# A product-key expert layer without gathers: the whole u and v tables streamed once, gates spread by one-hot products

## The chip, the cores and the metric

The kernel runs on one core of one Trainium2 chip, in one launch. The metric is the device time of that core in microseconds. The profile is of one execution by the hardware profiler; its span goes from the first instruction to the last.

## The reference, cut to what matters

Two blocks are computed in a row on 256 tokens of width 1024, all in float32. The first (convolution, neighbourhood attention, gated delta rule, 32 experts of which each token takes 2) is untouched, and so is the mixer of the second (gated linear attention and block attention). The change is in the last layer, a PEER layer with 8 heads and 128 x 128 = 16384 experts of one u row and one v row each:

```python
def peer_ffn(xn, w_query, subkeys, u_tab, v_tab):
    q = (xt @ w_query).reshape(T, PEER_HEADS, 2, PEER_QDIM // 2)
    s = jnp.einsum('thpd,hpkd->thpk', q, subkeys).astype(jnp.float32)
    sv, si = lax.top_k(s, PEER_TOPK)              # 16 of 128, twice per head
    cand = (sv[:, :, 0, :, None] + sv[:, :, 1, None, :]).reshape(T, PEER_HEADS, 256)
    cand_id = (si[:, :, 0, :, None] * PEER_NKEYS + si[:, :, 1, None, :])...
    top_s, pos = lax.top_k(cand, PEER_TOPK)       # 16 of the 256
    expert = jnp.take_along_axis(cand_id, pos, axis=-1)
    gate = jax.nn.softmax(top_s, axis=-1)
    ...
        ug = u_tab[ec]
        vg = v_tab[ec]
        act = jax.nn.gelu(jnp.einsum('thkd,td->thk', ug, xc), approximate=False)
        w = gc * act
        return jnp.einsum('thk,thkd->td', w, vg)
```

So each of the 256 tokens has 8 x 16 = 128 picks out of 16384 experts.

## The kernel before

The tokens are two tiles (t = 0, 1) of 128 tokens on the 128 partitions. All matrix operands are float32. Five engines run instruction streams of their own, tied by semaphores. The second block is written out by hand as a list of jobs (`block2_jobs`): a job is one PSUM bank filled by TensorE and emptied by ScalarE ("A") or VectorE ("D"), six banks go round, and TensorE waits for a bank's last reader with `btaken`.

Around the change, TensorE's order for t = 1 is: attention scores (`moba_scores`, jobs s10 to s13), the turning of x of tile 0 (`to_features("xT", 0, x)`), query and key scores of head pair 0 (q00, sc00), the turned softmax (`moba_turned(1)`), the values of both attentions, the turned mixer output (yT1), the output projection in two halves (`out_projected(1, n)`, jobs wo10 and wo11), xT1, and then the PEER layer. `query(t, g)` makes the queries of two heads of one token tile: four outputs of eight accumulated products each, 128 x 128 by 128 columns, so 32 matmuls (`features_of`, L1844). `key_scores` (L1999) is four more. Queries q01 to q13 are done inside the stage of the picks, eight products at a time.

The stage of the picks has one step per pick number i of 256 (128 of each tile). For all 128 tokens of the tile:

- GpSimd gathers row `idx` of `peer_uv` (u and v beside each other, 8 KB a token, 1 MB a pick) into one of 18 places (L2346, L2352, L2357);
- VectorE multiplies the u part with the normalized token and sums it (`dot`, L3387);
- ScalarE takes the gelu, multiplies it with the gate, and writes it on a diagonal, `diag` (L1277, L1282, L1288);
- TensorE multiplies that 128 x 128 diagonal with the gathered v, 512 columns at a time, summing in PSUM over the picks of the tile (`values`, L2016). There are 2 x 256 such matmuls, less 2 that VectorE does itself (`SHARED`): 510.

```python
                        for n in range(2 if i < 16 * N_STEP - SHARED else 1):
                            last = pe.matmul(ps[V_BANK[t] + n][:, :], diag[:, i % 4, :], v_row(i)[:, n * 512:(n + 1) * 512],
```

The routing (`route(r, part)`, L3306 to L3380) of the eight pairs of heads is cut in 25 parts that VectorE does between the dots. `result` (L3405) adds the PSUM sums to x, and SyncE writes the output (L907).

In the first layer, `feature_major` (L1351) has the same operands as the new product: a weight tile of 128 x 128 held in TensorE, and hT, 256 tokens wide, streamed through it. A call is 8 products; a job of two calls (`two_chunks`) is 16 matmuls.

Of the kernel before, what the change touches and what calls it, by code (L numbers as in the profile page):

```python
# [19 lines left out]
P = 128  # L20
T = 256
# [273 lines left out]
LATE_QUERIES = ((0, 2), (0, 3), (1, 0), (1, 1), (1, 2), (1, 3))  # L295
STEPS = 8
FIRST = 6


def block2_jobs():  # L300


    def some(eng, *names):
        return [(name, eng) for name in names]

    jobs = some("A", "nT00") + some("D", "nT01") + some("A", "pq0", "pk0") + some("D", "sr0", "gr0", "gqk0")
    jobs += some("A", "nT10") + some("D", "nT11") + some("A", "pv0", "al0", "gvv0") + some("D", "qT0", "kT0")
    jobs += some("A", "ggt0") + some("D", "s00", "s01", "s02", "s03") + some("A", "pq1", "pk1") + some("D", "sr1")
    jobs += some("A", "kst00", "kst01") + some("D", "at00", "at01", "p00") + some("A", "p01") + some("D", "gr1", "gqk1")
    jobs += some("D", "st0", "st1", "o0") + some("A", "pv1", "al1", "go00", "go01", "gvv1", "yT00")  # L310
    jobs += some("D", "yT01", "wo00") + some("A", "qT1", "kT1") + some("D", "wo01", "s10", "s11") + some("A", "xT00")
    jobs += some("D", "xT01", "s12", "s13", "q00") + some("A", "kst10", "kst11")
    jobs += some("D", "sc00", "at10", "at11", "p10") + some("A", "p11") + some("D", "p12") + some("A", "p13", "ggt1")
    jobs += some("D", "st2", "o1") + some("A", "go10", "go11", "yT10") + some("D", "yT11", "wo10", "wo11")
    jobs += some("A", "q01", "sc01", "xT10") + some("D", "xT11")
    for t, g in LATE_QUERIES:
        jobs += some("A", f"q{t}{g}", f"sc{t}{g}")
    return jobs
# [9 lines left out]
V_BANK = (6, 0)  # L328


def uv_plan(n):


    done = {q: FIRST + 2 * (STEPS * j + 4) for j, q in enumerate(LATE_QUERIES)}
    steps = [("q00", (13,)), ("row", (15,)), ("p13", (17,)), ("o1", (16,)), ("go11", (12,)), ("yT10", (14,)),
             ("wo10", (0, 1)), 2, ("wo11", (2, 3)), FIRST]
    for i in range(4):
        steps += [done[(1, i)], (f"q1{i}", (4 + 2 * i, 5 + 2 * i))]
    steps.append(n)
    plan, v = [], 0  # L340
    for step in steps:
        if isinstance(step, int):
            for i in range(v, step):
                if len(plan) < n:
                    plan.append((plan[i][0], None, i + 1))
            v = step
        else:
            plan += [(place, step[0], 0) for place in step[1]]
    assert len(plan) == n
    return plan  # L350


UV_PLACES = 18
APART = 3
SHARED = 2
EARLY = 72


def batches(n):


    return ([(i, 2) for i in range(0, EARLY, 2)] + [(i, BATCH) for i in range(EARLY, n - 24, BATCH)]
            + [(i, 2) for i in range(n - 24, n - 8, 2)] + [(i, 1) for i in range(n - 8, n)])


PICKS = batches(16 * TT * PH)
UV_PLAN = uv_plan(16 * TT * PH)
UV_TURN = [sum(UV_PLAN[m][0] == UV_PLAN[i][0] for m in range(i + 1)) for i in range(len(UV_PLAN))]
# [24 lines left out]
def two_blocks(nc, io):  # L393
    ctx = ExitStack()
    with ctx:
# [114 lines left out]
        def R(*shape):  # L510
# [50 lines left out]
        qp = [[W(9216, 4, P), W(6656, 4, P), W(6656, 4, P), W(6656, 4, P)],  # L561
              [W(7168, 4, P), W(6656, 4, P), W(6656, 4, P), W(6656, 4, P)]]
        nw_score = [nw[:, 512 * i:512 * i + 512].rearrange("p (a b) -> p a b", a=4) for i in range(2)]
        scores = [[W(7168, 4, PK), W(9728, 4, PK), nw_score[0], nw_score[1]],
                  [W(9728, 4, PK), W(7168, 4, PK), nw_score[0], W(6656, 4, PK)]]

        NG = PH // 2
        N_ROUTE, N_STEP = TT * NG, TT * PH
# [10 lines left out]
        e0 = W(11616, 2, 16)  # L579
        e1 = W(11648, 2, 16)  # L580
        gates = W(11680, N_ROUTE, 2, 16)
        idx = W(11936, N_STEP, 16).bitcast(U32)
        dots = W(12192, N_STEP, 16)
        gel = W(12448, N_STEP, 16)
        w_cur = W(12704, N_STEP, 16)
        gsum = W(12960, 2)
        idx_u = W(12964, APART).bitcast(U32)
        idx_v = W(12968, APART).bitcast(U32)
        diag = W(6144, 4, P)
# [132 lines left out]
        in_nw3 = sem("in_nw3")  # L722
        in_nw4 = sem("in_nw4")
# [19 lines left out]
        row_used = sem("row_used")  # L743
# [6 lines left out]
        idx_ready = sem("idx_ready")  # L750
        uv_landed = [sem(f"uv_landed{i}") for i in range(UV_PLACES)]
        v_landed = [sem(f"v_landed{i}") for i in range(APART)]
        dotted = sem("dotted")
        v_free = sem("v_free")
        weighed = sem("weighed")
        gates_ready = sem("gates_ready")
        diag_ready = sem("diag_ready")
# [14 lines left out]
        uv_own = [W(13312, 2 * D), consts[:, C_UINC:C_UINC + 2 * D], W(7680, 2 * D),  # L772
                  mod[:, 0:2, :].rearrange("p a d -> p (a d)"), W(2048, 2 * D), W(4096, 2 * D)]

        def uv_rows(i):

            place = UV_PLAN[i][0]
            if place >= 12:
                return uv_own[place - 12]
            return ring[:, (3 + place // 2) % RING, place % 2 * 2 * D:place % 2 * 2 * D + 2 * D]  # L780

        def u_row(i):

            return uv_rows(i)[:, 0:D]

        def v_row(i):

            return uv_rows(i)[:, D:2 * D]
# [8 lines left out]
        def _(sp):  # L797
# [103 lines left out]
            sp.wait_ge(tok_ready, 3)  # L901
            sp.dma_start(nw[:, :], io["norm2_w"].to_broadcast([P, D])).then_inc(in_nw4, 16)
            out_v = io["out"].rearrange("(a p) d -> p a d", p=P)
            for t in range(TT):
                for turn, n in enumerate((0, 1) if t == 0 else (1, 0)):
                    sp.wait_ge(p_taken, 2 * t + turn + 1)
# [4 lines left out]
        def _(act):  # L911
# [307 lines left out]
            def key_scores(t, g):  # L1219
                act.wait_ge(s2_ready, t + 1)  # L1220
                move(scores[t][g], f"sc{t}{g}", four, scale=rstd[:, 4 + t:5 + t])
# [34 lines left out]
            turned_in(1)  # L1256
            features_in("xT", 0, cols2)
            root(4)
            moba_exps(1)
            states_in(1)  # L1260
# [3 lines left out]
            gla_out(1)  # L1264
            move(hT[:, 0:4, P:T], "yT10", four)

            def exp_gates(gates_of, turn):
                act.wait_ge(e_in, turn)
                act.activation(gates_of, gates_of, ACT.Exp).then_inc(e_act, 1)

            def applied(first, last):
                for b, (i, size) in enumerate(PICKS):
                    if not first <= i < last:
                        continue
                    s, k0 = i // 16, i % 16
                    act.wait_ge(dotted, i + size)
                    act.activation(gel[:, s, k0:k0 + size], dots[:, s, k0:k0 + size], ACT.Gelu).then_inc(weighed, 1)  # L1277
                    if k0 == 0:
                        act.wait_ge(gates_ready, s + 1)
                    act.wait_ge(weighed, i + b + 1)  # L1280
                    for k in range(k0, k0 + size):
                        act.activation(w_cur[:, s, k:k + 1], gel[:, s, k:k + 1], ACT.Copy,  # L1282
                                       scale=gates[:, s // 2, s % 2, k:k + 1]).then_inc(weighed, 1)
                    for k in range(k0, k0 + size):
                        act.wait_ge(weighed, i + k - k0 + b + 2)
                        if i + k - k0 > 3:
                            act.wait_ge(v_free, i + k - k0 - 3)
                        act.activation(diag[:, k % 4, :], ident, ACT.Copy,  # L1288
                                       scale=w_cur[:, s, k:k + 1]).then_inc(diag_ready, 1)
                    if i in (16, 26):  # L1290
                        h = (16, 26).index(i)
                        exp_gates(gates[:, 1, h, :], 3 + h)
                    if i % 32 == 12 and i > 32 and i // 32 + 1 < N_ROUTE:
                        exp_gates(gates[:, i // 32 + 1], i // 32 + 4)

            exp_gates(gates[:, 0, 0, :], 1)
            applied(0, 4)
            exp_gates(gates[:, 0, 1, :], 2)
            applied(4, FIRST)
            root(5)  # L1300
            query(0, 1)
            applied(FIRST, FIRST + 2)
            key_scores(0, 1)
            features_in("xT", 1, cols2)
            at = FIRST + 2
            for j, (t, g) in enumerate(LATE_QUERIES):
                turn = FIRST + 2 * (STEPS * j + 5)
                applied(at, turn)
                query(t, g)
# [2217 lines left out]
```

## Time and profile before

| what | value |
|---|---|
| median of 3 runs | 1497.39 us (1497.29 to 1497.94) |
| the profiled execution: span, first to last instruction | 1496.2 us |
| TensorE busy | 1373.3 us (92%) |
| VectorE busy | 781.1 us (52%) |
| ScalarE busy | 342.0 us (23%) |
| GpSimd busy | 357.0 us (24%) |
| HBM read | 549.16 MB |

The profiler gives the profiled execution no time beside its span; the median of the runs is 1.2 us above it. "Busy" of TensorE is time in which at least one matmul was under way. One operation of the program can leave more than one record in the trace.

### The profile page before, as it was taken

What the parts mean: (1) busy time and instruction counts of PE and PEld (TensorE: products, weight loads), DVE (VectorE), ACT (ScalarE), POOL (GpSimd) and SP (SyncE); (2) the same over time, 40 slices, a digit from 0 to 9 for tenths busy, and PEclk for the clock granted to TensorE, in tenths of its full rate; (3) what the DMA queues carried; (4) which work ended last, traced back from release to release, by engine and by line L of the source; (5) the groups of instructions that cost most, each with busy time, mean ns of one, the idle gap of its engine ahead of it and who ended that gap; (6) DMA issues with size and microseconds to landing.
All of it is one profiled execution on the core that took longest, in us unless ns stands there. A gap on an engine that the chain in (4) does not pass through costs nothing.

```text
span 1496.2 us, 17190 instructions
## 1 busy us (share of the span) xinstructions
PE 1373.3 (92%) x6322; PEld 717.4 (48%) x6322; DVE 781.1 (52%) x1820; ACT 342.0 (23%) x970; POOL 357.0 (24%) x321
## 2 busy tenths in 40 slices
PE   6999999999999999999999999997987777877887
PEld 4886765444444444443566665543543333323332
DVE  2257664332332332233525788757576766667545
ACT  1435312000000000001334434322322231322123
POOL 0005403000000000000000345554554445454450
PEclk9999999999999999999999999999999999999999
DMA  9743789999999999999343699999999999999997
GB/s 382 302 148 131 287 332 347 423 427 426 425 424 426 422 426 427 424 425 427 140 169 113 249 421 421 421 420 421 421 421 421 421 422 421 422 421 422 420 422 301
DMA packets 65444, 551.36 MB, mean 369 GB/s; under 512 B 9264, under 2 KB 9536, under 8 KB 11856
## 3 DMA queue, kind: packets, MB, share of 16 engines
q1 hardware_dynamic: 26944, 278.06, 45.2%
q0 software_dynamic: 38416, 272.17, 44.0%
q8 instruction: 53, 0.87, 0.2%
q14 instruction: 31, 0.25, 0.0%
HBM read 549.16 MB, written 1.05 MB: 368 GB/s over the span
## 4 chain that ended last, share of the span: by engine, by line
PE 65%; DMA 27%; DVE 3%; ACT 2%; POOL 1%; issue 1%; DVEq 0%; POOLq 0%; SPq 0%; ACTq 0%
DMA ring<-peer_uv_d,work 18%; PE ps L2116 14%; PE ps L2016 10%; PE ps L2166 7%; PE ps L1357 6%; DMA work<-peer_uv_d,work 5%; PE ps L1844 4%; PE ps L1351 4%; PE ps L1805 4%; PE ps L2126 3%; DMA work<-expert_w_d 2%; PE ps L1673 2%; PE ps L1587 1%; PE ps L1496 1%; PE ps L1365 1%
## 5 line engine op out<-in xcount | busy, mean ns | idle before, releaser
L2016 PE MATMUL ps<-ring,work 128*128 128x512 f32 x604 | 286.4, 623 | 65.9 <-ACT work L1288 65.0
L3387 DVE CUSTOM_DVE_ANT_0 ring<-ring,work 128x1024 f32<-128x1024 f32 x152 | 186.5, 1227 | 128.8 <-DMA ring<-peer_uv_d,work 128.1
L2016 PEld LDWEIGHTS ps<-ring,work 128*128 128x128 f32 x604 | 116.1, 199 | 223.7 <-issue 133.4
L2346 POOL DMA_INDIRECT ring<-peer_uv_d,work x149 | 171.6, 1152 | 199.2 <-PE ps L2016 163.5
L2116 PE MATMUL ps<-ring,work 128*64 128x512 f32 x704 | 188.6, 592 | 1.1 <-DMA work<-expert_w_d 0.6
L2016 PE MATMUL ps<-work 128*128 128x512 f32 x272 | 125.9, 609 | 17.9 <-ACT work L1288 17.9
L1277 ACT ACTIVATE work<-work 128x2 f32<-128x2 f32 (+2 forms) x92 | 18.8, 204 | 408.4 <-DVE work L3387 408.4
L2116 PEld LDWEIGHTS ps<-ring,work 128*64 128x64 f32 x704 | 61.6, 137 | 100.4 <-issue 100.4
L3387 DVE CUSTOM_DVE_ANT_0 work<-work 128x1024 f32<-128x1024 f32 x68 | 83.2, 1224 | 48.8 <-DMA work<-peer_uv_d,work 48.6
L2318 POOL DMA_DIRECT2D mod<-subkeys_d x1 | 0.5, 548 | 452.2 <-DVEq L2995 452.2
L1130 ACT ACTIVATE work<-ps 128x512 f32<-128x512 f32 x16 | 9.6, 597 | 429.2 <-PE ps L2116 429.2
L1357 PE MATMUL ps<-ring,hT 128*128 128x512 f32 (+1 forms) x256 | 105.7, 567 | 0.0
L2928 DVE TENSOR_TENSOR work<-work,ps 128x512 f32<-128x512 f32 x16 | 11.0, 687 | 175.7 <-PE ps L2116 175.7
L2346 POOL DMA_INDIRECT work<-peer_uv_d,work x68 | 80.8, 1188 | 63.0 <-PE ps L2016 55.4
L2016 PEld LDWEIGHTS ps<-work 128*128 128x128 f32 x272 | 51.1, 195 | 83.0 <-issue 55.3
L2166 PE MATMUL ps<-ring,work 128*64 128x512 f32 x352 | 85.0, 595 | 0.7 <-DVE work L2934 0.7
L1288 ACT ACTIVATE work<-consts_sb,work 128x128 f32<-128x128 f32 x256 | 84.1, 387 | 4.4 <-PE ps L2016 4.1
L1844 PEld LDWEIGHTS ps<-hT,ring 128*128 128x128 f32 x640 | 75.7, 192 | 12.9 <-issue 12.4
L1844 PE MATMUL ps<-hT,ring 128*128 128x128 f32 x640 | 76.5, 275 | 0.0
L1357 PEld LDWEIGHTS ps<-ring,hT 128*128 128x128 f32 x256 | 47.8, 190 | 51.0 <-issue 48.9
L2116 PE MATMUL ps<-work 128*64 128x512 f32 x200 | 70.4, 592 | 0.0
L2941 DVE TENSOR_TENSOR work<-ps,mod 128x512 f32<-128x512 f32 x32 | 22.1, 691 | 89.2 <-PE ps L2166 89.2
(500 smaller groups left out, 1919.4 us busy)
## 6 DMA issues: line engine op xcount, KB each, us to landing
ring<-expert_w_d SPq DMA_DIRECT2D x66, 2048.0 KB, 22.7
work<-expert_w_d SPq DMA_DIRECT2D x32, 1024.0 KB, 22.6
ring<-w_ada_d SPq DMA_DIRECT2D x12, 2048.0 KB, 9.3
ring<-w_in_d SPq DMA_DIRECT2D x11, 2048.0 KB, 20.2
consts_sb<-expert_w_d SPq DMA_DIRECT2D x10, 1024.0 KB, 17.1
mod<-expert_w_d SPq DMA_DIRECT2D x9, 1024.0 KB, 17.8
hT<-expert_w_d SPq DMA_DIRECT2D x9, 1024.0 KB, 21.6
ring<-w_out_d SPq DMA_DIRECT2D x4, 2048.0 KB, 8.9
```

The lines of the kernel that those rows point to most:

```text
L1288: act.activation(diag[:, k % 4, :], ident, ACT.Copy, scale=w_cur[:, s, k:k + 1]).then_inc(diag_ready, 1)
L1351: last = pe.matmul(b[0:n, at:at + T], wt[:, k, c0:c0 + n], hT[:, k, :], start=(k == 0), stop=(k == KC - 1))
L1357: last = pe.matmul(b[:, at:at + n], hT[:, k, t * P:(t + 1) * P], wt[:, k, c0:c0 + n], start=(k == 0), stop=(k == KC - 1))
L1673: last = pe.matmul(ps[MID.bank(f"w{t}{n}")][:, :], mixT[k][:, t * P:(t + 1) * P], slot(N_HEAD - 2 + n)[:, k, :], start=(k == 0), stop=(k = ...
L1805: last = pe.matmul(b[:, c * P:(c + 1) * P], h_tok[:, t, k * P:(k + 1) * P], pm[:, t, :], start=(t == 0), stop=(t == TT - 1))
L1844: last = pe.matmul(b[0:n, at:at + P], wt[:, k, c0:c0 + n], hT[:, k, t * P:(t + 1) * P], start=(k == 0), stop=(k == KC - 1))
L2016: last = pe.matmul(ps[V_BANK[t] + n][:, :], diag[:, i % 4, :], v_row(i)[:, n * 512:(n + 1) * 512], start=(i % (16 * PH) == 0), stop=(i == ...
L2116: last = pe.matmul(b[u * CAP:(u + 1) * CAP, :], xeT[:, k, u * CAP:(u + 1) * CAP], wt[u](k), start=(k == 0), stop=(k == KC - 1), skip_group ...
L2126: pe.matmul(b[:, :], pgT[:, t, :], y_sb[:, n * 512:(n + 1) * 512], start=True, stop=True).then_inc(f_done, 1)
L2166: last = pe.matmul(b[u * CAP:(u + 1) * CAP, :], actT[:, c, u * CAP:(u + 1) * CAP], wt[u](c)[:, n * 512:(n + 1) * 512], start=(c == 0), sto ...
L2346: pool.indirect_dma_start(out=uv_rows(i), out_offset=None, in_=io["peer_uv"], in_offset=bass.IndirectOffsetOnAxis(ap=idx[:, s, k:k + 1], a ...
L3387: dve.tensor_tensor_reduce(out=u_row(i), in0=u_row(i), in1=h_tok[:, i // (16 * PH), :], scale=1.0, scalar=0.0, op0=ALU.mult, op1=ALU.add, ...
```

## The change

The gathers, the dots on VectorE, the diagonals and the `values` products go. u and v are two arrays now, each in 128 blocks of 128 experts (512 KB a block), and every block is read once by SyncE's queue into one of 7 places.

- **u half.** For each block, 8 accumulated matmuls 128 x 128 by 256 columns give u . x for 128 experts and all 256 tokens; ScalarE takes the gelu of two blocks at a time (`expert_acts`) into `acts`, which holds all 16384 x 256 values on the chip (in the ring of weight tiles and in the work area).
- **Routing** runs on VectorE at the same time, in 20 parts, both heads of a pair always together; the index isn't composed any more. Positions i and j of the picks and their gates are turned to [pick, token] by TensorE (`picks_turned`).
- **Spreading.** For groups of 8 tokens VectorE builds one-hot rows of j (8 x 128) and of i (8 x 64, times the gate), and TensorE multiplies them for each token (`gates_spread`: 128 x 128 by 64 columns, 8 a group, 64 groups), which gives the gates of 64 blocks at a time; VectorE multiplies them into `acts` (`weights`).
- **v half.** For each block, two token tiles and two halves of the width, one matmul 128 x 128 by 512 columns (`expert_outputs`), all summed in 4 PSUM banks.
- **The end of block 2** has another order: x is normalized on VectorE (`normalized`) before it is turned, `moba_turned(1)` comes right behind xT0, q00 behind it, q01 stands whole ahead of yT1, and the six other queries come in a row ahead of the u half. The load of `norm2_w` goes.

```diff
-            for i in range(whole):
-                pool.indirect_dma_start(
-                    out=uv_rows(i), out_offset=None, in_=io["peer_uv"],
-                    in_offset=bass.IndirectOffsetOnAxis(ap=idx[:, s, k:k + 1], axis=0),
+            for n in range(2 * N_BLK):
+                if n >= STREAM:
+                    sp.wait_ge(streamed, n - STREAM + 1)
+                elif n == 3:
+                    sp.wait_ge(tok_ready, 3)
+                elif n == 4:
+                    sp.wait_ge(b2, BLK2.done("s13"))
+                elif n == 5:
+                    sp.wait_ge(b2, BLK2.done("sc13"))
+                src = io["peer_u"][n, :, :] if n < N_BLK else io["peer_v"][n - N_BLK, :, :]
+                sp.dma_start(stream[n % STREAM], src).then_inc(stream_landed[n % STREAM], 16)
...
+STREAM = 7
+TURN_AT = (14, 42)
+EXP_AT = (9, 36)
+SPREAD_U = [min(G_PASS, max(0, (q - 32) * G_PASS // 30)) for q in range(U_PAIRS)]
+SPREAD_V = [min(G_PASS, (i + 2) * G_PASS // 60) for i in range(HALF)]
...
+                def expert_inputs(q):
+                    b = ps[U_BANKS[q % 2]]
+                    if q >= 2:
+                        pe.wait_ge(gelu_done, 2 * (q - 1))
+                    for i in range(2):
+                        wt = stream_tile(2 * q + i)
+                        for k in range(KC):
+                            last = pe.matmul(b[:, i * T:(i + 1) * T], wt[:, k * P:(k + 1) * P], hT[:, k, :],
+                                             start=(k == 0), stop=(k == KC - 1))
+                        last.then_inc(streamed, 1)
...
+                    out = ps[G_BANKS[g % 2]][:, :].rearrange("p (i b) -> p b i", b=G_TOK)
+                    for u in range(G_TOK):
+                        last = pe.matmul(out[:, u, :], hot_j[g % 2][:, u, :], hot_i[g % 2][:, u, :],
+                                         start=True, stop=True)
...
+                    for t in range(TT):
+                        for n in range(2):
+                            last = pe.matmul(ps[V_BANKS[2 * t + n]][:, :], acts[h][t][:, i % HALF, :],
+                                             wt[:, n * 512:(n + 1) * 512], start=(i == 0), stop=(i == N_BLK - 1),
...
+                for q in range(U_PAIRS):
+                    expert_inputs(q)
+                    if q in TURN_AT:
+                        picks_turned(TURN_AT.index(q))
+                    for g in range(spread, SPREAD_U[q]):
+                        gates_spread(g)
...
+                for i in range(N_BLK):
+                    expert_outputs(i)
+                    if i < HALF:
+                        for g in range(spread, SPREAD_V[i]):
+                            gates_spread(G_PASS + g)
...
+            for q in range(U_PAIRS):
+                expert_acts(q)
+                if q in EXP_AT:
+                    exp_gates(EXP_AT.index(q))
+                if q in TURN_AT:
+                    picks_copied(TURN_AT.index(q))
...
-                gla_keys(1)
-                gate_part(1, 2)
-                key_scores(0, 0)
-                gla_scores(1)
-                gate_part(2, 4)
-                moba_turned(1)
-                gate_part(4, KC)
+                gla_keys(1)
+                gate_part(0, 2)
+                gla_scores(1)
+                pe.wait_ge(s2_ready, 1)
+                to_features("xT", 0, h_tok)
+                moba_turned(1)
+                query(0, 0)
+                gate_part(2, KC)
...
+                o(dve.tensor_tensor(hot_i[g % 2], bc(consts[:, C_IOTA + h * HALF:C_IOTA + (h + 1) * HALF].unsqueeze(1),
+                                                     [P, G_TOK, HALF]), of(0, HALF), ALU.is_equal))
+                o(dve.tensor_tensor(hot_j[g % 2], bc(consts[:, C_IOTA:C_IOTA + P].unsqueeze(1), [P, G_TOK, P]), of(1, P),
+                                    ALU.is_equal))
+                sync()
+                o(dve.tensor_tensor(hot_i[g % 2], hot_i[g % 2], of(2, HALF), ALU.mult))
...
+            for r in range(1, N_ROUTE):
+                dve.wait_ge(b2_a, BLK2.taken(f"sc{r // NG}{r % NG}"))
+                routes(r)
+                if r == NG - 1:
+                    gates_scaled(0)
+            one_hots(0)
+            for g in range(2 * G_PASS):
+                if g + 1 < 2 * G_PASS:
+                    one_hots(g + 1)
+                weights(g)
+                if g == 4:
+                    sync()
+                    gates_scaled(1)
+            result()
```

## Rows read from the trace of the kernel before

**Rows 1.** Page: busy time of the engines, and the span in 40 slices (part 2)

```profile
PE 1373.3 (92%) x6322; PEld 717.4 (48%) x6322; DVE 781.1 (52%) x1820; ACT 342.0 (23%) x970; POOL 357.0 (24%) x321
...
PE   6999999999999999999999999997987777877887
...
PEclk9999999999999999999999999999999999999999
DMA  9743789999999999999343699999999999999997
```

**Rows 2.** Windows: two stretches, busy time of each engine, clock, DMA share, GB/s

```profile
300.00:720.00 420.00, 419.01 (x2033) 181.73 (x2029) 131.71 (x278) 16.22 (x31) 2.08 (x4) 1.00 1.01 425
1000.00:1480.00 480.00, 384.94 (x953) 171.79 (x952) 306.78 (x733) 126.74 (x457) 218.25 (x189) 0.94 1.01 421
```

**Rows 3.** Groups by line and shape, TensorE: records | busy us, mean ns | idle

```profile
L2016 PE MATMUL ps<-ring,work 128*128 128x512 f32 x604 | 286.4, 623 | 65.9 <-ACT work L1288 65.0 <-DMA ring<-peer_uv_d,work 0.8
...
L2016 PE MATMUL ps<-work 128*128 128x512 f32 x272 | 125.9, 609 | 17.9 <-ACT work L1288 17.9
...
L1844 PE MATMUL ps<-hT,ring 128*128 128x128 f32 x640 | 76.5, 275 | 0.0
...
L1351 PE MATMUL ps<-hT,ring 128*128 128x256 f32 x256 | 56.5, 380 | 0.0
L2016 PE MATMUL ps<-consts_sb,work 128*128 128x512 f32 x72 | 39.1, 670 | 18.1 <-ACT work L1288 18.1
L2016 PE MATMUL ps<-mod,work 128*128 128x512 f32 x72 | 36.1, 626 | 0.0
```

**Rows 4.** Timeline of TensorE in the first layer: start, us, what

```profile
60.75 14.06 PE L1351 MATMUL ps<-hT,ring 128*128 128x256 f32 x64
...
110.58 7.07 PE L1351 MATMUL ps<-hT,ring 128*128 128x256 f32 x32
```

**Rows 5.** Chain of work that ended last, 770 to 1000 us: start, us, what

```profile
805.65 6.87 PE ps L1357 x16
...
833.66 3.71 PE ps L1915 x32
...
845.85 1.09 PE ps L1835 x8
...
858.31 6.87 PE ps L1357 x16
...
868.61 3.57 PE ps L1844 x32
872.18 3.44 PE ps L2016 x8
875.62 0.89 PE ps L1999 x8
```

**Rows 6.** Groups by line and shape, VectorE, from 820 us on

```profile
L3387 DVE CUSTOM_DVE_ANT_0 ring<-ring,work 128x1024 f32<-128x1024 f32 x152 | 186.5, 1227 | 128.8 <-DMA ring<-peer_uv_d,work 128.1 <-DVE small L2737 0.2 <-DVE x L3405 0.2
...
L3350 DVE TENSOR_TENSOR work<-consts_sb,work 128x512 f32<-128x512 f32 x12 | 8.2, 685 | 0.0
...
L3338 DVE FIND_INDEX8 work<-work 128x8 uint32<-128x256 f32 x16 | 6.6, 419 | 0.0
...
L3306 DVE MAX8 work<-work 128x8 f32<-128x128 f32 x20 | 4.5, 280 | 0.1
```

**Rows 7.** Timeline of ScalarE, 808 to 850 us

```profile
824.47 0.49 ACT L1193 ACTIVATE work<-work,small 128x256 f32<-128x256 f32 x1
...
841.50 0.38 ACT L1207 ACTIVATE work<-ps 128x256 f32<-128x256 f32 x1 [1.21 <-PE ps L1959]
```

**Rows 8.** Timeline of all engines at the end of the span

```profile
1488.85 3.67 PE L2016 MATMUL ps<-ring,work 128*128 128x512 f32 x8 [0.83 <-DMA ring<-peer_uv_d,work]
...
1492.12 1.52 DVE L3405 TENSOR_TENSOR x<-x,ps 128x512 f32<-128x512 f32 x2
...
1492.90 1.17 SPq L907 DMA_DIRECT2D out_d<-x  x2
```

More of the change, by code:

```diff
@@ L310, in block2_jobs @@
     jobs += some("D", "st0", "st1", "o0") + some("A", "pv1", "al1", "go00", "go01", "gvv1", "yT00")
[L311 to L317, printed above, removed]
+    jobs += some("D", "yT01", "wo00") + some("A", "qT1", "kT1") + some("D", "wo01", "s10", "s11", "s12", "s13")
+    jobs += some("A", "kst10", "kst11") + some("D", "at10", "at11") + some("A", "xT00") + some("D", "xT01", "p10")
+    jobs += some("A", "p11") + some("D", "p12") + some("A", "p13") + some("D", "q00") + some("A", "ggt1")
+    jobs += some("D", "st2", "o1", "sc00") + some("A", "go10", "go11", "q01", "yT10") + some("D", "yT11")
+    jobs += some("A", "sc01") + some("D", "wo10", "wo11") + some("A", "q02", "sc02", "q03", "xT10") + some("D", "xT11")
+    jobs += some("A", "sc03", "q10", "q11", "sc10", "q12", "sc11", "q13", "sc12", "sc13")
     return jobs
@@ L327 @@
             apart=(("ggt1", 6), ("q00", 7)))
[L328 to L368, printed above, removed]
+N_BLK = PK
+U_PAIRS = N_BLK // 2
+HALF = N_BLK // 2
+U_BANKS = (6, 7)
+G_BANKS = (0, 1)
+V_BANKS = (2, 3, 4, 5)
+T_BANKS = (2, 3)
+G_TOK = 8
+G_TILE = P // G_TOK
+G_PASS = TT * G_TILE
+STREAM = 7
[3 more added lines that the diff above has]
+SPREAD_V = [min(G_PASS, (i + 2) * G_PASS // 60) for i in range(HALF)]
 B2_LAST = ("pq1", "pk1", "gqk1", "pv1", "gvv1", "ggt1")
@@ L578, in two_blocks @@
         tjf = W(11584, 2, 16)
-        e0 = W(11616, 2, 16)
-        e1 = W(11648, 2, 16)
         gates = W(11680, N_ROUTE, 2, 16)
[L582 to L589, printed above, removed]
+        e0 = W(11936, N_ROUTE, 2, 16)
+        e1 = W(12192, N_ROUTE, 2, 16)
+        picks = W(12448, 3, T)
+        gsum = W(13216, PH)
+        hot_j = [W(13312 + 1024 * i, G_TOK, P) for i in range(2)]
+        hot_i = [W(9216 + 512 * i, G_TOK, HALF) for i in range(2)]
+        acts = [[ring[:, 4:6, :], ring[:, 2:4, :]], [ring[:, 0:2, :], W(0, 2, 4096)]]
+        acts = [[a.rearrange("p s n -> p (s n)").rearrange("p (i n) -> p i n", i=HALF) for a in half] for half in acts]
+        stream = [consts[:, 256:1280], consts[:, 1280:2304], mod[:, 0, :], W(8192, D), mod[:, 1, :], mod[:, 2, :],
+                  mod[:, 3, :]]
         mixT = [c3[:, 0, :], c3[:, 1, :], na_out[:, 0, :], na_out[:, 1, :]] + [hT[:, k, :] for k in range(4, 8)]
@@ L749, in two_blocks @@
         e_act = sem("e_act")
[L750 to L757, printed above, removed]
+        gates_summed = sem("gates_summed")
+        scores_used = sem("scores_used")
+        routed = sem("routed")
+        stream_landed = [sem(f"stream_landed{i}") for i in range(STREAM)]
+        streamed = sem("streamed")
+        gelu_done = sem("gelu_done")
+        turned_full = sem("turned_full")
+        picks_in = sem("picks_in")
+        hot_ready = sem("hot_ready")
+        g_done = sem("g_done")
+        w_ready = sem("w_ready")
+        v_done = sem("v_done")
         p_taken = sem("p_taken")
@@ L1219, in key_scores @@
             def key_scores(t, g):
-                act.wait_ge(s2_ready, t + 1)
-                move(scores[t][g], f"sc{t}{g}", four, scale=rstd[:, 4 + t:5 + t])
+                if t and g >= 2:
+                    act.wait_ge(tok_ready, 3)
+                move(scores[t][g], f"sc{t}{g}", four)
             def weighted_sums(t):
@@ L1264, in _ @@
             gla_out(1)
+            query(0, 1)
             move(hT[:, 0:4, P:T], "yT10", four)
[L1267 to L1294, printed above, removed]
@@ L2001, in key_scores, with stream_tile @@
                     last.then_inc(b2, 1)
-                def values(first, last_):
-                    for i in range(first, last_):
-                        t = i // (16 * PH)
-                        if i == 0:
-                            btaken("ggt1")
-                            btaken("q00")
-                        if i == 16 * PH:
-                            btaken("sc13")
-                        pe.wait_ge(diag_ready, i + 1)
-                        if i >= 16 * N_STEP - APART:
-                            pe.wait_ge(v_landed[i - 16 * N_STEP + APART], 16)
-                        for n in range(2 if i < 16 * N_STEP - SHARED else 1):
-                            end = 16 * PH * (t + 1) - (SHARED if n and t else 0) - 1
-                            last = pe.matmul(ps[V_BANK[t] + n][:, :], diag[:, i % 4, :], v_row(i)[:, n * 512:(n + 1) * 512],
-                                             start=(i % (16 * PH) == 0), stop=(i == end),
+                def stream_tile(n):
+                    pe.wait_ge(stream_landed[n % STREAM], 16 * (n // STREAM + 1))
+                    return stream[n % STREAM]
@@ L2097, in second_block @@
[L2097 to L2106 removed]
+                query(0, 2)
+                key_scores(0, 2)
@@ new lines, in second_block @@
+                query(0, 3)
+                pe.wait_ge(s2_ready, 2)
+                to_features("xT", 1, h_tok)
+                key_scores(0, 3)
+                query(1, 0)
+                query(1, 1)
+                key_scores(1, 0)
+                query(1, 2)
+                key_scores(1, 1)
+                query(1, 3)
+                key_scores(1, 2)
+                key_scores(1, 3)
+                assert bn[0] == len(BLK2.names)
+                btaken("ggt1")
+                btaken("q00")
```

386 lines of the change are left out of this document (152 added, 234 removed).

## The prediction

> **What bounds the kernel now.** I read the page first, then windows, then TensorE's groups by shape, then the chain around 850 us. On the page [rows 1] the reader is to see two stretches. TensorE is at 9 tenths or more of nearly every slice from the second to the 28th; in the last third it falls to 7 or 8 tenths while the DMA line stands at 9. The windows give numbers for both [rows 2]. From 300 to 720 us TensorE is busy 419.0 of 420 us at a granted clock of 1.00. From 1000 to 1480 us, the stage of the picks, DMA has a share of 1.01 at 421 GB/s and TensorE is busy 384.9 of 480 us. A pick is 1 MB (1.049 million bytes), 2.49 us at that rate. So the stage that the change replaces is bound by the gathers. But TensorE has only 20% of idle time there: it is no resource that can take much more. The rest of the prediction is that count.
>
> **The price of one float32 matmul.** This decides everything, and it isn't the mean of a group. L2016 has 604 + 272 + 72 + 72 = 1020 records [rows 3] for 510 matmuls of the program; L1844 has 640 for 2 x 32 of the gated attention's projection and 8 x 32 of the queries, 320. So a float32 matmul leaves two records and costs twice what one record takes of the stream. "Mean ns" (609 to 670) overlaps with its neighbour and is no price either. From unbroken pieces of the chain [rows 5]: two picks are 4 matmuls of 512 columns, 8 records, 3.44 us, so 0.860 us each (the output projection, 8 matmuls in 6.87 us, says 0.859). A query, 128 columns: 3.57 us for 16, 0.223 us. 64 columns: 3.71 us for 16, 0.232 us, so below 128 columns nothing is saved. The new u product has the shape of `feature_major`: 64 records in 14.06 us less 0.16 us for the last one's tail, 32 matmuls at 0.434 us; a 16-matmul job takes 7.07 us, 0.432 to 0.442 us with and without the tail [rows 4].
>
> The Trainium skill ("TensorE: Matmul & The Clock Gate", back-to-back issue gap) gives about 131 ns as the sustained spacing of 512-column matmuls, and "FP8 and Floating Point Precision" (TensorE Precision Notes) four passes for true FP32; an estimate from both is 0.52 us a matmul instead of 0.86, and by it the v term below would be 268 us instead of 440. This trace doesn't agree, unbroken pieces included.
>
> **What goes.** The picks' 510 matmuls (439 us of TensorE), 256 dots of 1.2 us on VectorE [rows 6], 256 diagonals, 272 MB of gathers. This frees little on the path: the v products come back in the same number and shape.
>
> **What comes, on TensorE.**
> - u: 128 blocks x 8 = 1024 matmuls x 0.434 = 444.8 us (442 to 452).
> - v: 128 x 2 x 2 = 512 matmuls x 0.860 = 440.3 us.
> - spreading: 64 groups x 8 = 512 matmuls of 64 columns x 0.232 = 118.7 us. The low end is 0.223 (114). Its output is written to PSUM 8 words apart, which no row shows; the nearest dearer shape is the 256-column one, 0.434, so at most 222 us. I take 0.232: the row with the same operands.
> - turning the picks: 6 transposes at 1.09 / 8 us [rows 5], 0.7 us.
>
> Together 1004.5 us, against the 620 us from 872 us to the last matmul, which now hold nearly all of the picks and the queries between them.
>
> **When the u half begins.** wo01 ends at 805.65 + 6.87 = 812.5, and before's yT1 begins at 845.85 [rows 5], with TensorE busy all but 0.6 us between. After the change the same work lies there, with these differences. The second half of q01 moves in: 16 matmuls, 3.6 us. xT0 now follows the attention scores, keys, two gate parts and 4 more scores (about 4.8 us, to 817.3), needs VectorE's sum of squares, ScalarE's root and the normalized x, and ends near 818.5. Behind it stands `moba_turned(1)`, which needs eight exponentials that today end at 824.47 + 0.49 + 0.19 for the accumulator's read, about 825.1 [rows 7], and which the normalizing pushes back by about 0.7 us on VectorE. Today q00 covers this wait; after the change nothing does: 7.3 us idle (0 if the exponentials were early, 10 if the normalizing costs more). The 0.6 us wait ahead of yT1 goes, since q01 covers it. So yT1 starts at 845.85 + 3.6 + 7.3 - 0.6 = 856.1. Then in a row: yT1 and xT1 at 0.9 each, two halves of the projection 13.9, six queries 6 x 32 x 0.223 = 42.8, six key scores at 0.89 = 5.3 and sc01 0.9, and 2.2 us for three places where TensorE waits for a copy that picks cover today (ahead of sc02, q10, sc13). 66.9 us: the u half begins at 923.0. VectorE's routing of pair 0 leaves block 2's end; it hadn't held TensorE up there.
>
> **What lies beside and costs nothing.** DMA: a block is 0.52 MB, 1.25 us at 421 GB/s, against 3.5 us of TensorE in either half; seven places hold 24 us of work. SyncE's queue holds blocks 3 to 6 back until tok_ready, s13 and sc13, and block 5 is wanted 17 us after sc13. ScalarE: two gelus of 128x256 for 6.9 us of TensorE, 0.38 us each by the nearest read of PSUM [rows 7]. VectorE, routing: 20 scans of 128 at 0.28, 10 of 256 and 2 + 4 sums of 256 at 0.42, 4 passes of 512 at 0.685 [rows 6], and some small ones: 17.4 us a pair (the small ones, 2.6 us, are an estimate from the span they fill). It can go on from xT1, about 890. Pairs 0 to 3 are done at 953; the exponentials of their gates sit behind block pair 9 on ScalarE (992), the gates at 994, and TensorE wants them behind pair 14, at 1027. Pairs 4 to 7 are done at 1064; the first spreading is wanted at 1154. If this cover went, its cost would be the lateness alone. VectorE, spreading: one-hot rows 0.69 + 1.23 + 0.69 and the product 0.69, 3.3 us a group, while TensorE takes over 8 us from one group to the next. So no wait of another engine enters the sum.
>
> **Sum.** 923.0 + 444.8 + 118.7 + 0.7 + 440.3 = 1927.5. From the last matmul (1488.85 + 3.67 = 1492.5) to the span's end are 3.7 us, an addition and the output's transfer [rows 8]; the same stands at the new end. Span 1931.2. The median of the runs lies 1.2 us above the span of the profiled execution: **1932 us, 29% slower.** The clock is taken as 1.00, as in 420 us of unbroken work [rows 2].
>
> **Rivals.**
> 1. *A matmul costs what one record costs* (faster). If the two records of a float32 matmul were not both of its own time, u would be 222 us, v 220, spreading 59, and the kernel 923 + 502 + 4.9 = 1430 us, 4.5% faster; it is what one gets from the column of means or from busy time by records. It decides below 1492.5 - 923 = 569.5 us for the terms of TensorE, 57% of my price. Against it: 1020 records for 510 matmuls, and 3.44 us for two picks. 1%.
>    By the Trainium skill's figure above ("TensorE: Matmul & The Clock Gate", back-to-back issue gap), scaled over the three terms, an estimate is 0.61 x 1004 us and 1541 us in all, still slower; as no row comes near it, under 1%.
> 2. *The granted clock falls* as in the picks' stage, 0.94 [rows 2]: 1004.5 / 0.94, 64 us more, 1996 us. There TensorE idles a fifth of the time; in the new halves it has no reason to. 4%.
> 3. *The spaced writes to PSUM are slow*: up to 0.434 us for each spreading matmul, 103 us more, 2035 us. 4%.
> 4. *VectorE becomes late.* If routing took twice its sum, pairs 4 to 7 would end near 1160 and the first spreading would wait 7 us, 1939 us; inside the range. 3%.
>
> **How the numbers follow.** 87% for the forecast; it is the likeliest, so the time is its 1932. Its terms reach from 1912 (no idle at `moba_turned`, low ends of u and spreading) to 1950. The range takes in a quarter of the way to the dear spreading and most of the clock's loss: 1905 to 1975. Left out are the ends of rivals 2 and 3 and rival 1, under one in ten. A measurement tells 0.2% from no change here. Faster 1% (rival 1), within 0.2% under 1%, slower 98%: the sum has to be wrong by 435 us to change sign, and u alone is 445.
>
> **What would show it.** TensorE over 98% busy from 923 us on, clock 1.00; about 4096 records in the two halves (2048 matmuls); 13.9 us for 64 records of the u product; DMA share near a third; waits of VectorE and ScalarE for TensorE only; a gap of 5 to 10 us at L1904. Wrong would be: waits of TensorE on hot_ready, routed or stream_landed, or spreading pieces over 1.9 us for 8.

## The result, and the profile after

The kernel went from 1497.39 to 1925.48 us (1925.44 to 1925.59, 3 runs): 1.286 times the time before, interval 1.2837 to 1.2883. Forecast were 1932 us, 29% slower, range 1905 to 1975. The profiled execution has a span of 1923.6 us, 7.6 us under the span of the sum.

First the page, its busy line and the slices, against [rows 1]:

```profile
PE 1895.0 (99%) x9396; PEld 1219.3 (63%) x9396; DVE 666.3 (35%) x1494; ACT 208.6 (11%) x471; POOL 55.2 (3%) x61
...
PE   7999999999999999989999999999999999999999
...
PEclk9999999999999999989999999999999999999999
DMA  9538899999999992320344443333333333344442
```

TensorE has no slice under 9 tenths but the first and the 18th, and in the last 20 slices, the stage of the change, the DMA line stands at 2 to 4 where it had been full. Windows over the u half with its spreading, and over the rest (busy us of PE, PEld, DVE, ACT, POOL; granted clock; DMA share; GB/s), against [rows 2]:

```profile
923.00:1470.00 547.00, 547.00 (x2742) 473.20 (x2742) 208.23 (x514) 51.10 (x139) 0.00 (x0) 1.00 0.41 135
1470.00:1923.00 453.00, 450.37 (x1370) 225.93 (x1368) 82.05 (x106) 0.00 (x0) 0.00 (x0) 1.00 0.40 131
```

547.00 us of 547. Nothing else is near its limit: VectorE 38%, DMA share 0.41. From 923 to 1923 us TensorE left 4110 records, the 4096 of the forecast and 14 of other lines; it waited for no stream block, no gate and no one-hot row. The terms of the sum can be read from the chain of work that ended last (start, us, what): the last block of pure queries, the u half before spreading, one round of spreading and u, one of spreading and v, and the long end.

```profile
914.86 7.15 PE ps L1800 x64
922.01 1.86 PE ps L1948 x16
923.87 103.60 PE ps L1963 x480
1027.80 131.23 PE ps L1963 x608
1159.03 1.73 PE ps L1980 x16
1160.76 6.96 PE ps L1963 x32
...
1435.82 1.73 PE ps L1980 x16
1437.55 6.92 PE ps L1991 x16
...
1683.42 236.97 PE ps L1991 x552
```

L1963 is the u product, L1980 the spreading, L1991 the v product. In all three two records are one matmul: 32 records for the 16 matmuls of a block pair, 16 for the 8 of a group.

### The profile page after: what moved, and what is told of

Read it like the earlier page. It is cut to its first block, busy times and chain, and to the rows that moved or that the text cites. A ratio compares the mean times of both kernels' runs of the same rounds, so it can differ in the third digit from the quotient of the medians.

```text
span 1923.6 us, 22373 instructions
## 1 busy us (share of the span) xinstructions
PE 1895.0 (99%) x9396; PEld 1219.3 (63%) x9396; DVE 666.3 (35%) x1494; ACT 208.6 (11%) x471; POOL 55.2 (3%) x61
## 3 DMA queue, kind: packets, MB, share of 16 engines
HBM read 413.89 MB, written 1.05 MB: 216 GB/s over the span
## 4 chain that ended last, share of the span: by engine, by line
PE 96%; DMA 2%; DVE 1%; ACT 1%; SPq 0%; issue 0%; DVEq 0%
PE ps L1963 23%; PE ps L1991 23%; PE ps L2109 11%; PE ps L2159 6%; PE ps L1980 6%; PE ps L1313 5%; PE ps L1800 4%; PE ps L1761 3%; PE ps L1307 3%; PE ps L2119 3%; DMA ring<-w_ada_d 2%; PE ps L1629 1%; PE ps L1543 1%; PE ps L1452 1%; PE ps L1321 0%; PE ps L1357 0%
## 5 line engine op out<-in xcount | busy, mean ns | idle before, releaser
L1963 PE MATMUL ps<-hT,mod 128*128 128x256 f32 x1152 | 256.9, 380 | 0.0
L1963 PEld LDWEIGHTS ps<-hT,mod 128*128 128x128 f32 x1152 | 217.5, 190 | 28.8
L1991 PE MATMUL ps<-mod,ring 128*128 128x512 f32 x440 | 200.3, 594 | 0.0
L1991 PEld LDWEIGHTS ps<-mod,ring 128*128 128x128 f32 x440 | 82.1, 190 | 95.7 <-issue 95.7
L1963 PE MATMUL ps<-hT,consts_sb 128*128 128x256 f32 x608 | 135.5, 380 | 0.0
L1980 PEld LDWEIGHTS ps<-work 128*128 128x128 f32 x1024 | 124.0, 192 | 16.8 <-issue 15.3
L1963 PEld LDWEIGHTS ps<-hT,consts_sb 128*128 128x128 f32 x608 | 114.8, 190 | 15.2
L1980 PE MATMUL ps<-work 128*128 128x64 f32 x1024 | 121.0, 272 | 0.0
L1991 PE MATMUL ps<-consts_sb,ring 128*128 128x512 f32 x216 | 98.2, 594 | 0.0
L3354 DVE TENSOR_TENSOR work<-consts_sb,work 128x1024 f32<-128x1024 f32 x64 | 78.0, 1218 | 0.0
L1991 PEld LDWEIGHTS ps<-consts_sb,ring 128*128 128x128 f32 x216 | 40.4, 190 | 47.8 <-issue 47.8
```

The lines of the kernel that those rows point to most:

```text
L1963: last = pe.matmul(b[:, i * T:(i + 1) * T], wt[:, k * P:(k + 1) * P], hT[:, k, :], start=(k == 0), stop=(k == KC - 1))
L1980: last = pe.matmul(out[:, u, :], hot_j[g % 2][:, u, :], hot_i[g % 2][:, u, :], start=True, stop=True)
L1991: last = pe.matmul(ps[V_BANKS[2 * t + n]][:, :], acts[h][t][:, i % HALF, :], wt[:, n * 512:(n + 1) * 512], start=(i == 0), stop=(i == N_BL ...
L3354: o(dve.tensor_tensor(hot_j[g % 2], bc(consts[:, C_IOTA:C_IOTA + P].unsqueeze(1), [P, G_TOK, P]), of(1, P), ALU.is_equal))
```

## The experiments

All start from one of the two kernels. Experiments 1, 8, 9 and 10 are medians of four runs, the others have one run each. The kernel before, run beside them, took 1496.4 to 1497.4 us (medians; its single runs lie between 1496.3 and 1499.7).

**1. Does the type set the price?** The stream, hT of the u half, the activations and the one-hot rows in float16, cast by the DMA on its way in, so the products lose precision. The blocks are issued from GpSimd's queue in place of SyncE's. Order and number of matmuls stay.

```diff
-                sp.dma_start(stream[n % STREAM], src).then_inc(stream_landed[n % STREAM], 16)
+                pool.dma_start(low[n % STREAM], src).then_inc(stream_landed[n % STREAM], 16)
...
+        low = [a.bitcast(LP)[:, 0:D] for a in stream]
+            act.activation(h_low, hT[:, :, :], ACT.Copy).then_inc(h_rounded, 1)
```

> The u blocks, v blocks, hT for the u half, the activations and the one-hot rows are held as float16 (the stream casts on its way in, from GpSimd's queue; the tables in memory stay float32). Columns, number of matmuls and order are unchanged. Theory A (float32's price of four times one stream of columns sets the two halves): u, v and spreading cost TensorE a quarter, about 0.11, 0.22 and 0.11 us each, 280 us together, and something else binds: the stream at 1.25 us a block up to block pair 32 (1005 us), then VectorE, which ends routing near 1064 and takes 3.3 us for each of the groups: 1170 at the end of the u half, 1276 at the end of the first half of v, then 64 blocks at 1.25 us, 1356, in all about 1361 us. Rival B (the halves cost what they do because 2048 matmuls and weight loads are issued, whatever the type): 1925 us. Rival C (VectorE or the stream was already close to binding): between 1700 and 1900 us.

Measured 1323.61 us (1323.25 to 1324.28), 0.884 of the kernel before (0.8826 to 0.8855). Rivals B and C are out. TensorE's timeline of this kernel, two v blocks (four matmuls each) and, earlier, one u block:

```profile
1003.05 1.05 PE L1957 MATMUL ps<-work,consts_sb 128*128 128x256 f16 x8
...
1252.20 0.60 PE L1985 MATMUL ps<-mod,ring 128*128 128x512 f16 x2 [0.21 <-DMA mod<-peer_v_d]
1252.64 0.59 PE L1985 MATMUL ps<-mod,work 128*128 128x512 f16 x2
1253.49 0.61 PE L1985 MATMUL ps<-mod,ring 128*128 128x512 f16 x2 [0.25 <-DMA mod<-peer_v_d]
1253.93 0.59 PE L1985 MATMUL ps<-mod,work 128*128 128x512 f16 x2
```

A float16 matmul leaves one record. From start to start two take 0.44 us, 0.22 each against 0.86; a u block's eight take 1.05 us less 0.17 for the tail, 0.11 each against 0.434: a quarter. The bound has moved as theory A says: first VectorE, then the stream, which TensorE waits for 0.2 us a block. The time was 37 us lower than expected, mostly for a reason of my own: I had left ScalarE's exponentials of the first gates, which sit behind block pair 9, at 992 us as in the float32 kernel. With u at the stream's pace pair 9 comes 43 us earlier, so routing ends at 1017 and not at 1064 us, 47 us earlier. Two terms went the other way: the last v blocks took 84 us and not 80, and from the last matmul (1313.5) to the end of the run were 10 us and not 5. The chain shows VectorE's work without a hole:

```profile
949.65 1.28 ACT L1250
953.26 1.16 DVE work L3274 x5
...
1027.17 1.15 DVE work L3361
1030.47 1.15 DVE work L3361
1033.77 1.15 DVE work L3361
...
1127.50 1.15 DVE work L3361
1229.17 4.33 PE ps L1985 x20
1233.78 6.79 DMA mod<-peer_v_d
```

3.30 us from group to group is what the rows said (3.3). While half 1 is spread between the first v blocks, VectorE is busy 98 of 104 us and TensorE 72:

```profile
1125.00:1229.00 104.00, 72.16 (x504) 36.19 (x503) 98.13 (x127) 0.66 (x2) 32.24 (x61) 0.99 0.94 152
```

**2, 3. One half at a time.**

> Only the v half in float16 (v blocks cast by GpSimd's queue, activations float16); u and the spreading float32. Theory A: the v products fall from 0.86 to about 0.22 us. The first 64 blocks then go at the pace of spreading, 32 groups of 3.3 us of VectorE against 64 x 0.87 + 55 = 111 us of TensorE, about 112 us in place of 276; the last 64 at the stream's 1.25 us a block, 80 us in place of 220: 1925 - 304 = 1621 us. Rival (the type has no part in the price): 1925 us.

Measured 1623.34 us: 2 us off. TensorE is busy 110.00 of 110 us while it spreads between v blocks (windows of this kernel), and then the stream binds at a DMA share of 1.11:

```profile
1425.00:1535.00 110.00, 110.00 (x764) 82.67 (x764) 94.90 (x122) 0.00 (x0) 33.53 (x64) 1.00 0.92 147
1535.00:1613.00 78.00, 63.56 (x248) 19.15 (x247) 0.00 (x0) 0.00 (x0) 30.16 (x58) 1.00 1.11 204
```

> Only u and the spreading in float16 (u blocks cast by GpSimd's queue, hT and one-hot rows float16); v float32. Theory A: the u half falls to the pace of the stream up to pair 32 (1005 us), waits for routing (about 1064), then goes at 3.3 us of VectorE a group to 1170; the v half is 440 us of TensorE and 32 groups at about 0.9 us, 29 us: 1639 + 4.9, about 1644 us. Rival (the type has no part): 1925 us.

Measured 1589.7 us, 54 below: 41 us are the same misplaced exponentials (the u half ended at 1129 and not at 1170 us), and 15 that spreading in float16 takes 0.45 us a group and not 0.9, 32 times. The v half, in float32, has its old price: its 1024 records take 441.2 us of the chain in this kernel and in the changed one.

So each half carries its own cost: v in float16 saves 302 us, u with the spreading 336, both together 602, 36 less than their sum. The 36 us are the spreading of half 1. Beside a float32 v half, its float16 form saves TensorE 41 us (32 groups at 0.45 in place of 1.73). With v in float16 too, the v half takes 187 us in place of 191, since VectorE paces its first part and the stream the rest.

**4. Was the kernel before bound by its gathers?** One matmul per pick in place of two; the output's second half gets the sums of the first.

```diff
-                        for n in range(2 if i < 16 * N_STEP - SHARED else 1):
+                        for n in range(1):
```

> The kernel before the change with one matmul per pick in place of two (the second half of the output's width gets the sums of the first), gathers and dots as they were. TensorE loses 254 matmuls of 0.86 us, 218 us. Theory A (the stage of the picks is bound by gathers at 2.49 us a pick): 1480 to 1497 us, some gain only from 873 to 932 us, where TensorE worked off gathers that had come early. Rival (TensorE at 80% busy was the bound in fact, by its waits on the diagonals): 1300 to 1400 us.

Measured 1499.86 us in one run, against 1497.36 beside it: nothing gained. That is 3 us above the expected range, and at the edge of what single runs of the kernel before gave. The expected gain from 873 to 932 us didn't come, for the gathers were at their limit there too (first line, the kernel before). The second line, of this run, shows TensorE's work gone and nothing in its place:

```profile
873.00:932.00 59.00, 59.00 (x241) 34.53 (x240) 48.46 (x140) 26.09 (x79) 31.89 (x25) 1.00 1.01 420
...
1000.00:1480.00 480.00, 287.21 (x562) 121.42 (x561) 306.25 (x732) 126.94 (x460) 217.41 (x188) 0.77 1.01 421
```

Busy fell from 384.9 [rows 2] to 287.2 us although the granted clock fell from 0.94 to 0.77 with it; DMA stayed at 1.01 and 421 GB/s. So 218 us of v products, at 0.86 us each, cost nothing there. The other half wasn't taken away; with both, TensorE was busy 385 of 480 us under the gathers. That cover is what the change threw away.

**5. Is VectorE near the path?** The wide one-hot rows built twice.

```diff
+                sync()
+                o(dve.tensor_tensor(hot_j[g % 2], bc(consts[:, C_IOTA:C_IOTA + P].unsqueeze(1), [P, G_TOK, P]), of(1, P),
+                                    ALU.is_equal))
```

> VectorE builds the wide one-hot rows twice, 1.2 us more for each of 64 groups, 78 us of its time in all, with the same result. Theory A (VectorE has more than 4 us to spare in every group): no change, 1925 to 1926 us. Rival (VectorE's turn at each group holds TensorE up a little each time): up to 78 us more, 2003 us.

Measured 1924.56 us, no change. There are 78.4 us of new work, in this group, and from 1200 to 1465 us TensorE stays busy 265.00 of 265 us:

```profile
L3357 DVE TENSOR_TENSOR work<-consts_sb,work 128x1024 f32<-128x1024 f32 x64 | 78.4, 1225 | 2.2
```

**6, 7. What sets the price of spreading?** In the first, outputs side by side; in the second, one matmul of 128 columns for two tokens.

```diff
-                    out = ps[G_BANKS[g % 2]][:, :].rearrange("p (i b) -> p b i", b=G_TOK)
+                    out = ps[G_BANKS[g % 2]][:, :].rearrange("p (b i) -> p b i", b=G_TOK)
```

> The spreading writes each token's 64 values to PSUM side by side in place of 8 words apart, and VectorE reads them with the stride instead; same values. Theory A (0.216 us for such a matmul is the load of its weights, the stride of the output costs nothing): no change, 1925 to 1926 us. Rival (the stride has a part in the 0.216 us): down to about 0.11 us each, 55 us less, 1870 us.

Measured 1925.52 us. The stride costs nothing at this price, and rival 3's dearer one was never there: the group is 121.0 us busy, 272 ns a record, in both kernels.

```diff
-                    for u in range(G_TOK):
-                        last = pe.matmul(out[:, u, :], hot_j[g % 2][:, u, :], hot_i[g % 2][:, u, :],
+                    for u in range(0, G_TOK, 2):
+                        last = pe.matmul(out[:, u:u + 2, :], hot_j[g % 2][:, u, :], hot_i[g % 2][:, u:u + 2, :],
```

> The spreading does two tokens with one matmul of 128 columns (with the one-hot rows of the first of them, so gates of every other token are spread wrongly): 256 matmuls of 128 columns in place of 512 of 64. Theory A with the price set by the 128-column weight load (a matmul of 64 columns costs as much as one of 128): 256 x 0.22 = 57 us in place of 110.7, so 1872 us. Rival (price by columns, the same number in all): no change, 1925 us.

Measured 1871.31 us, 0.7 off, in part by luck: the u half of this run began at 927.0 us, 3.1 us later than in the changed kernel (TensorE was 3.9 us late at xT0 already, ahead of anything that the edit touches), and the two halves saved 57 us, 54 of it in the spreading and 1.5 each in u and v. A round of spreading in the chain of this kernel:

```profile
1162.17 0.89 PE ps L1980 x8
1163.06 6.91 PE ps L1963 x32
```

0.89 us for 4 matmuls of 128 columns, where 8 of 64 columns took 1.73. Twice the columns cost 3% more each, so the number of matmuls sets the price there, not the columns. That the 128-column weight load is what each of them pays for is argued and not shown: weight loads and matmuls were halved together. What speaks for it is that the records of the loads follow each other without a gap inside a group, while between v products there are gaps of 0.24 us. A least price of any float32 matmul would give the same time.

**8, 9. The hole ahead of the turned softmax.** Windows of the changed kernel around it:

```profile
817.00:824.00 7.00, 0.92 (x8) 0.50 (x6) 3.99 (x6) 6.46 (x21) 0.00 (x0) 0.69 0.00 0
824.00:828.00 4.00, 4.00 (x19) 4.00 (x20) 1.38 (x2) 0.92 (x2) 0.00 (x0) 0.50 0.00 0
828.00:835.00 7.00, 7.00 (x57) 7.00 (x56) 0.00 (x0) 1.56 (x2) 0.00 (x0) 0.86 0.01 2
```

and its timeline of TensorE:

```profile
823.97 3.67 PE L1860 MATMUL ps<-consts_sb,work 128*128 128x128 f32 x16 [6.08 <-ACT work L1154]
827.43 8.51 PE L1800 MATMUL ps<-hT,ring 128*128 128x128 f32 x64
```

The idle time was foreseen (7.3 us; 6.1 here, and 1.0 ahead of xT0). What comes after it wasn't: at a granted clock of 0.50, 1.2 GHz, the softmax's transposes take 3.67 us, and the query 8.51.

The Trainium skill ("TensorE: Matmul & The Clock Gate", The HAM clock gate) gives this gate two ratios, 4/8 and 8/8, and puts the lower one down to idleness. The window at 0.50 behind 6 us of idleness agrees.

What the low clock costs isn't the same each time. With the same 6.08 us hole, the query behind it took 8.51 us here, 7.70 us in experiments 6 and 7, and 7.31 us, its usual time, in experiment 5:

```profile
824.61 3.38 PE L1860 MATMUL ps<-consts_sb,work 128*128 128x128 f32 x16 [6.08 <-ACT work L1154]
827.82 7.31 PE L1800 MATMUL ps<-hT,ring 128*128 128x128 f32 x64
```

Against 1.97 and 7.31 us (experiment 9), softmax and query lost 2.9 us here and 1.4 us in experiment 5.

Two ways to fill it:

```diff
-                moba_turned(1)
-                query(0, 0)
+                query(0, 0)
+                moba_turned(1)
```

> Query and copy of pair 0 go back ahead of the turned softmax, as before the change; nothing else moves. The trace shows TensorE idle 6.1 us at L1860 for eight exponentials, and q00 is 7.2 us of work that needs none of them. Theory A (every idle microsecond of TensorE is on the path): 6 us less, 1919.5 us (1919 to 1920.5). Rival: the wait comes back at the next job, because the turned softmax then starts later and its copies and the attention values follow it: 1923 to 1926 us.

```diff
-                moba_turned(1)
-                query(0, 0)
-                gate_part(2, KC)
+                gate_part(2, KC - 1)
+                moba_turned(1)
+                query(0, 0)
+                gate_part(KC - 1, KC)
```

> Five of the six gate parts of t = 1, 4.3 us of TensorE that need neither xT0 nor the exponentials, go ahead of the turned softmax in place of behind it. Theory A (the 6.1 us hole ahead of L1860 costs its length and the clock after it: 1.9 us more for the turned softmax and 1.1 us for the query behind it at 1.2 GHz): the hole shrinks to 1.8 us and the clock stays at 2.4 GHz, 4.3 + 3.0 = 7.3 us less, 1918 us (1917.5 to 1919.5). Rival (only the hole's length counts): 1921 us. Second rival (the wait moves behind the softmax): 1925 us.

The first gave 1922.82 us (1922.35 to 1923.42), 2.7 us less and not 6, just under its rival's range and far from theory A, though the wait didn't come back at a later job, as the rival had it; the second 1918.85 us (1918.43 to 1919.51), 6.6 us of the 7.3. Timelines of TensorE, each with a window over the time behind the hole, of the first and of the second:

```profile
822.08 10.15 PE L1800 MATMUL ps<-hT,ring 128*128 128x128 f32 x64 [3.50 <-issue]
832.07 1.91 PE L1860 MATMUL ps<-consts_sb,work 128*128 128x128 f32 x16
...
822.00:828.00 6.00, 5.92 (x28) 5.95 (x29) 0.00 (x0) 2.61 (x12) 0.00 (x0) 0.51 0.00 0
```

```profile
819.01 4.46 PE L1928 MATMUL ps<-ring,hT 128*128 128x512 f32 x10
825.25 1.97 PE L1860 MATMUL ps<-consts_sb,work 128*128 128x128 f32 x16 [1.78 <-ACT work L1154]
827.05 7.31 PE L1800 MATMUL ps<-hT,ring 128*128 128x128 f32 x64
...
824.00:828.00 4.00, 2.75 (x25) 2.75 (x26) 1.38 (x2) 2.52 (x9) 0.00 (x0) 1.00 0.00 0
```

A query needs xT0 copied out of PSUM (`btaken` of both its banks), so it couldn't begin behind xT0 either: 3.5 us of idleness stayed, and then a query of 10.15 us, begun at the low clock, where 7.31 is the usual. The gate parts need nothing, so the hole shrinks to 1.8 us, and softmax and query run at 1.97 and 7.31 us. So the gain of 2.7 us with q00 is what the hole lost, 6.1 less 3.5; the rest of the hole and the 2.8 us that the clock cost behind it stayed. With the gate parts 4.3 us of the hole go, and by the medians some 2.3 us of what the clock cost. The executions differ by a microsecond or more ahead of this place, so that last figure is rough.

**10. A version for the bound that float16 leaves.** VectorE's wide rows built once for both halves of the experts, the gate parts ahead:

```diff
+                if g < G_PASS:
+                    o(dve.tensor_tensor(hot_j[g], bc(consts[:, C_IOTA:C_IOTA + P].unsqueeze(1), [P, G_TOK, P]), of(1, P),
+                                        ALU.is_equal))
```

> The float16 version with the gate parts ahead of the turned softmax, and with the wide one-hot rows of all 256 tokens built once and kept (the freed half of the activations' space holds them) in place of once for each half of the experts: 32 operations of 1.2 us less on VectorE. Theory (in the float16 version VectorE is the bound from 953 to 1229 us and the stream of blocks after that, at 1.25 to 1.31 us a block): spreading of half 0 ends near 1120 us, that of half 1 near 1190 us, under the first v blocks; then 128 blocks at 1.28 us from 1120: 1284 + 8, about 1292 us (1280 to 1305). Rival (VectorE's wide rows are not what paces spreading): 1316 to 1324 us.

Measured 1291.51 us (1290.68 to 1292.32), 0.863 of the kernel before (0.8615 to 0.8643). Its windows, spreading of half 0 and then of half 1 under the v blocks:

```profile
1020.00:1125.00 105.00, 74.73 (x714) 59.35 (x712) 96.61 (x128) 22.34 (x62) 31.17 (x59) 0.95 0.90 148
1125.00:1190.00 65.00, 61.18 (x435) 31.38 (x434) 55.18 (x84) 0.00 (x0) 28.00 (x53) 1.00 1.11 205
1190.00:1280.00 90.00, 75.15 (x313) 23.89 (x312) 4.89 (x8) 0.00 (x0) 35.41 (x67) 1.00 1.11 208
```

VectorE paces up to 1125 us (96.6 of 105), the stream from there on.

## Why the prediction was right, point by point

| term | forecast | measured (from the chain) |
|---|---|---|
| u half begins | 923.0 | 923.87 |
| u, 1024 matmuls | 0.434, 444.8 us | 0.433, 443.6 us in all |
| spreading, 512 | 0.232, 118.7 us | 1.73 / 8 = 0.216, 110.8 us in all |
| v, 512 | 0.860, 440.3 us | 236.97 / 276 = 0.859 in one piece, 441.2 us in all |
| turning the picks | 0.7 | 2 x 0.33 (1027.80 less 1027.47) |
| last matmul to end | 3.7 | 1920.4 to 1923.6, 3.2 us |
| span | 1931.2 | 1923.6 |
| median above span | 1.2 | 1.9 |

- **The price of a float32 matmul** was the step that decided, and it held: two records, 0.86 us at 512 columns. Rival 1 would have come from taking a record for a matmul; experiment 1 shows one record for one matmul, and that it belongs to another type. The prediction's estimate of 0.52 us, from the Trainium skill's 131 ns ("TensorE: Matmul & The Clock Gate", back-to-back issue gap) and four passes, is refuted as well. What fails in it is the 131 ns and not the four: even in float16 512 columns take 0.22 us here, a quarter of 0.86.
- **Spreading** is the term that was off, 8 us, nearly the whole error. I took the price of the attention's values (3.71 us for 16) because the shape was the same. TensorE doesn't wait inside that piece; from its first record to the next line's first are 3.62 us, 0.226 each, and why it stays dearer than 0.216 is open. The low end, 0.223, was nearer, and the true price was under both. The dear end of rival 3 is excluded by experiment 6.
- **Block 2's end** came to 0.9 us of its forecast, in part by luck: the hole was 1.2 us shorter than I said, xT0 ended 0.6 us early, and the low clock behind it, which I hadn't put in, took 2.9 us back. "It has no reason to" was true of the clock in the two halves (1.00) and not of this place.
- **Cover**: routing, spreading on VectorE, gelus and stream cost nothing, as forecast. VectorE waited 45.2 us in one piece for the exponentials of the first gates; I had 41 (953 to 994), though my list of what would show it names waits for TensorE only. Experiment 5 shows that 78 us more go unseen too. The DMA share was 0.41, not a third. The first spreading was wanted at 1159 and not at 1154 us, as 34 block pairs from 923 give, so rival 4 would have cost 5 us less than I said.
- **The end**: the run's time is 1.7 to 1.9 us above the span of its own execution in every run that has both. My 1.2 us set the median of the kernel before against another execution, one with a longer span.
- **The range**: its low end, 1912, doesn't add up; no idle time and the low ends of u and spreading give 1918.
- **What the cover was before** is now shown and not only argued, for half of the v products: without them the old kernel took as long.

The change trades a stage of 620 us, in which gathers and TensorE ran over each other, for 996.5 us (923.9 to 1920.4) of TensorE alone; 444 us of it are u products, which VectorE's dots had done under the gathers. Another 52 us stand ahead of it: the stage begins at 923.9 and not at 872.2, mostly because the queries that lay under the gathers now come before it.

## What to carry to other kernels

Before moving work to the engine that looks 80% busy, price it in whole operations of the program: count the trace's records against the loops, and take start-to-start times of an unbroken piece. Dense work on all 16384 experts beats sparse gathers here only if the operands of both halves are narrow: the same plan takes 1925 us in float32, 1623 with v alone in float16, 1590 with u alone, and 1324 with both (1292 with two small changes more), against 1497. A hole on TensorE costs its length and the low clock after it, here 1.4 to 2.9 us; fill it with work whose inputs are already there.

## What the runs showed of the hardware that was not expected

- In float32, matmuls on a 128 x 128 weight tile cost 0.216 us with 64 columns and 0.223 with 128 (0.056 with 64 in float16, 0.45 us for 8); writing the 64 columns to PSUM 8 words apart costs nothing.
- A stream that casts float32 to float16 in the DMA, issued from GpSimd, still delivers a 512 KB block every 1.3 us (experiment 1: 56 blocks in 72.5 us of the chain, 1240.6 to 1313.1), while the profile's GB/s counts 197 to 208, about half of what is read.
- After 6.1 us without work the clock stood at 0.50 for the next 4 us, and after 3.5 us (experiment 8) at 0.51 for 6 us; after a hole of 1.8 us at the same place it stayed at 1.00 in the window from 824 to 828 us. The same hole of 6.08 us cost 1.4 us in one execution and 2.9 us in another.
